# Dealing expert slots over the partitions of a gathered block instead of filling from partition 0

## The diff under test

A constant row `C_SLOT` holds, at each partition, the slot that lives there, and the one-hot of the slot is compared with this row instead of 0..127. Within a half of 64 partitions `partition_of` sends consecutive slots to different groups of four partitions. Ahead of it the slot is XORed with the low six bits of its column, and in single blocks (column below 64) odd slots move to the other half. VectorE has three more instructions for that on 32 (16 in layer 1) numbers per partition, and as many waits of its chain as before.

```diff
+C_SLOT = C_STEP + P
+C_FOLD = C_SLOT + P
...
+def partition_of(slot):
+
+    q = slot % HALF
+    lane = 4 * ((q ^ (q >> 3)) & 1) + ((q >> 1) & 3)
+    return slot - q + 32 * (q >> 5) + 4 * lane + ((q >> 3) & 3)
...
+    pack[:, C_SLOT + partition_of(p)] = p[None]
...
-                    link(V.tensor_scalar(sloti[1][:, n8, :], sloti[0][:, n8, :], IDS - 1, None, ALU.bitwise_and))
-                    link(V.tensor_scalar(sloti[2][:, n8, :], sloti[0][:, n8, :], 7, None, ALU.logical_shift_right))
-                    link(V.tensor_copy(slotc[:, n8, :], sloti[1][:, n8, :]))
+                    turn = slotp[:, n8, :].bitcast(I32)
+                    V.tensor_scalar(sloti[1][:, n8, :], sloti[0][:, n8, :], IDS - 1, None, ALU.bitwise_and)
+                    V.tensor_scalar(sloti[2][:, n8, :], sloti[0][:, n8, :], 7, None, ALU.logical_shift_right)
+                    link(V.tensor_scalar(turn, sloti[0][:, n8, :], 1, HALF - 1, ALU.logical_shift_right, ALU.bitwise_or))
+                    V.tensor_copy(slotc[:, n8, :], sloti[1][:, n8, :])
+                    link(V.scalar_tensor_tensor(turn, sloti[1][:, n8, :], PAIRS_AT, turn, ALU.bitwise_xor, ALU.bitwise_and))
+                    link(V.tensor_tensor(sloti[2][:, n8, :], sloti[2][:, n8, :], turn, ALU.bitwise_xor))
                     link(V.tensor_copy(slotp[:, n8, :], sloti[2][:, n8, :]))
...
-                    V.tensor_tensor(onep[i], cst[:, C_STEP:C_STEP + P].unsqueeze(1).to_broadcast([P, TOPK, P]),
+                    V.tensor_tensor(onep[i], cst[:, C_SLOT:C_SLOT + P].unsqueeze(1).to_broadcast([P, TOPK, P]),
                                     slotp[:, i, :].unsqueeze(2).to_broadcast([P, TOPK, P]), ALU.is_equal).then_inc(s["onehots"], 1)
```

More of the change, by code:

```diff
@@ L54 @@
 C_STEP = C_SEL + 32
-C_FOLD = C_STEP + P
+C_SLOT = C_STEP + P
+C_FOLD = C_SLOT + P
 C_ROW = C_FOLD + HALF
```

## The computation

```python
scores = sigmoid(h @ router_w)                    # h: 512 tokens in layer 0, 256 in layer 1; 1024 wide
top_e  = top_k(group_limited(scores + router_bias), 8)   # 8 of 64 experts for each token
gate   = scores[top_e] / scores[top_e].sum(-1) * 2.5
for each block of tokens of one expert e:
    hb  = silu(xb @ w1[e]) * (xb @ w3[e])         # w1, w3: 1024 x 256, w2: 256 x 1024, float32
    acc[tok] += (hb @ w2[e]) * gate
```

## Where the time went without the edit

| what | value |
|---|---|
| time, median of 3 runs | 2620.76 us (2618.77 to 2621.34) |
| span of the profiled execution | 2617.6 us |
| TensorE (PE) busy | 2484.3 us, 95% |
| VectorE (DVE) busy | 982.1 us, 38% |
| GpSimd (POOL) busy | 233.6 us, 9% |
| DMA moved | 733.84 MB, mean 280 GB/s |
| weight copies `arena<-in_w` | 405 of 1024 KB, median 16.9 us from issue to landing |
| token gathers by `idg` | 84, median 9.8 us to landing |
| result stores `results<-arena,ids` | 90, median 8.5 us to landing |
| chain that ended last | PE 69%, DMA 25%, DVE 4% |

### Its profile

One profiled execution on the slowest core, in us unless ns is written; L12 is line 12 of the kernel. 1 busy time (PEld: TensorE's weight loads), 2 busy tenths in 40 slices (PEclk: granted clock), 3 DMA queues, 4 the chain that ended last, 5 costly groups with the idle time before them and its releaser, 6 DMA issues.

```text
span 2617.6 us, 36012 instructions
## 1 busy us (share of the span) xinstructions
PE 2484.3 (95%) x12508; PEld 1680.1 (64%) x12508; DVE 982.1 (38%) x2221; ACT 525.7 (20%) x1167; POOL 233.6 (9%) x377
## 2 busy tenths in 40 slices
PE   7999999999999999999999799999998999999997
PEld 4878888888875455455545368778885544444443
DVE  1436624548167211111111286545717311111115
ACT  2234511325131111111111213234511000000000
POOL 0000000000000122111112000000000121111110
PEclk9999999999999999999999999999998999999999
DMA  9874445445365999999999674774453999999995
GB/s 329 266 231 142 146 135 166 146 148 173 129 231 208 379 420 409 418 414 394 413 415 398 266 260 147 243 238 153 145 172 112 366 412 396 401 394 395 388 383 235
DMA packets 293667, 733.84 MB, mean 280 GB/s; under 512 B 33366, under 2 KB 208606, under 8 KB 238352
## 3 DMA queue, kind: packets, MB, share of 16 engines
q1 hardware_dynamic: 267120, 681.78, 69.4%
q0 software_dynamic: 26400, 50.07, 5.0%
HBM read 725.62 MB, written 51.54 MB: 297 GB/s over the span
## 4 chain that ended last, share of the span: by engine, by line
PE 69%; DMA 25%; DVE 4%; SPq 1%; issue 1%; ACT 0%; DVEq 0%; ACTq 0%; POOLq 0%
DMA arena<-in_w 23%; PE psum L890 16%; PE psum L1175 14%; PE psum L1102 6%; PE psum L901 5%; PE psum L1317 3%; PE psum L916 3%; PE psum L1187 3%; PE psum L1137 2%; PE psum L1133 2%; PE psum L1355 2%; PE psum L771 1%; PE psum L753 1%; PE psum L1084 1%; PE psum L832 1%; DMA arena<-in_w_in 1%
## 5 line engine op out<-in xcount | busy, mean ns | idle before, releaser
L890 PE MATMUL psum<-arena 128*128 128x256 f32 x1984 | 445.6, 381 | 1.8 <-DMA arena<-in_w_in 1.0
L1175 PE MATMUL psum<-arena 128*128 128x512 f32 x832 | 381.1, 602 | 35.3 <-DMA arena<-in_w 35.3
L890 PEld LDWEIGHTS psum<-arena 128*128 128x128 f32 x1984 | 372.2, 190 | 60.7 <-issue 5.8
L1317 PE MATMUL psum<-arena 128*64 128x256 f32 (+1 forms) x2848 | 337.7, 382 | 21.7 <-DMA arena<-in_w 19.7
L1317 PEld LDWEIGHTS psum<-arena 128*64 128x64 f32 (+1 forms) x2848 | 213.4, 139 | 118.1 <-DMA arena<-in_w 15.8
L1175 PEld LDWEIGHTS psum<-arena 128*128 128x128 f32 x832 | 152.2, 193 | 197.7 <-issue 154.8
L1187 PE MATMUL psum<-arena 128*128 128x512 f32 x440 | 206.3, 612 | 5.9 <-DVE arena L2200 3.2
L1940 DVE SCALAR_TENSOR_TENSOR grow<-psum,par,grow 128x255 f32<-128x255 f32 (+1 forms) x304 | 136.1, 479 | 125.8 <-ACT grow L1531 120.2
L1102 PE MATMUL psum<-arena 128*128 128x256 f32 x768 | 173.2, 379 | 0.0
L2576 POOL DMA_INDIRECT results<-arena,ids x90 | 92.9, 1032 | 861.2 <-DVE arena L2474 469.9
L2474 DVE COPY arena<-psum 128x512 f32<-128x512 f32 x50 | 34.6, 691 | 342.3 <-PE psum L1187 195.3
(11 more groups left out here) (337 smaller groups left out, 2686.8 us busy)
## 6 DMA issues: line engine op xcount, KB each, us to landing
arena<-in_w SPq DMA_DIRECT2D x405, 1024.0 KB, 16.9
arena<-in_w_in SPq DMA_DIRECT2D x92, 1024.0 KB, 5.3
arena<-in_w_ada SPq DMA_DIRECT2D x32, 1024.0 KB, 7.9
arena<-results SPq DMA_DIRECT2D x24, 1024.0 KB, 9.9
arena<-in_w_br_ssm SPq DMA_DIRECT2D x24, 768.0 KB, 4.4
arena<-in_w_ada SPq DMA_DIRECT2D x8, 2048.0 KB, 14.9
arena<-cumulated SPq DMA_DIRECT2D x36, 384.0 KB, 4.2
arena<-in_w_br_four SPq DMA_DIRECT2D x12, 1024.0 KB, 5.2
```

Of the source, the lines that this page charges most:

```text
L890: last = mm(o[:, a, :], w[:, k, a * P:(a + 1) * P], rhs[:, k, :], start=k == 0, stop=k == ks - 1, skip_group_check=True)
L1175: last = mm(o.rearrange("p (a n) -> p a n", a=2), lhs(k), w[:, k, :, :], start=k == 0, stop=k == KD - 1)
L1317: last = mm(bank[0][c, a * FF:(a + 1) * FF], xTe[0][:, k, c], w13[b][:, k, a, :], start=k == 0, stop=k == KD - 1)
```

## Timing with the edit

Run time went down by 1.3%.

| | before | after |
|---|---|---|
| time, median | 2621.05 us (2618.77 to 2624.86, 4 runs) | 2588.09 us (2585.02 to 2589.85, 4 runs) |
| ratio | | 0.987 (95% interval 0.9858 to 0.9881) |
| span of the profiled execution | 2617.6 us | 2585.4 us |
| TensorE (PE) busy | 2484.3 us | 2481.9 us |

The kernel is 1.3% faster. TensorE does the same work in the same busy time; what went is waiting. The profile after, DMA queues (columns as in the earlier trace rows): the bytes are those of before, and the shares of the queues are within 0.4 points of them.

A forecast was written before the change was run, and what follows sets the result against it. In both MoE stages DMA and TensorE were taken to run nearly even, the gain bounded by TensorE's 55 us of waiting; 2620.8 us less 28 for layers 0 and 1, plus 1 for routing, gave 2594 us, range 2568 to 2618.

The forecast's parts named there:

- the longer routing chain: Routing, ahead of the first gather: three more small VectorE instructions in each layer, costing back about 1 us.
- a row's partition picks the DMA engine: Both MoE stages, gathered and stored rows: assumed, so filling from 0 up loads the engines of low partitions most.
- a weight copy ends with the slowest one: Weight copies, both MoE stages: the engine with most extra rows holds up the stage; no row read showed engines singly.
- TensorE's 55 us of waiting for weights: Both MoE stages: upper bound on the gain, from waits of 24.5 us in layer 0 and 30.5 in layer 1.
- layer 0 would give 8 us and layer 1 20 us: Expected gains by stage, about 8 and 20 us, entering the forecast as 28 us.
- the mis-sized term: Layer 1's gain, taken as about 20 us: share 0.96, fewer rows to move, idle engines, so more yield.
- the rows in excess: Slowest engine, both MoE stages: extra rows roughly estimated at 30 to 60 us, delaying weight copies by up to that.
- the sum: Whole kernel: 2620.8 - 28 + 1 = 2594 us.
- DMA share of 1.01: Layer 0's MoE stage: engines look full, so it should yield less than layer 1, about 8 us.

## Looking back

### Why the prediction was right

The prediction was 2594 us, a gain of 28 us less 1 us for the longer routing chain; measured were 2588.09 us against 2621.05.

The main cause of the outcome: sixteen groups of eight partitions (4k to 4k+3 and those 32 further on, in each half of 64) each have a share of the DMA of their own. Filling slots from partition 0 up gave the groups of low partitions far more token rows than the others (331 against 137 in layer 0, 248 against 24 in layer 1), so that weight copies, which go to all partitions, waited for the fullest group. Counted from the routing, the most loaded group held 331 rows in layer 0 and 248 in layer 1, where even shares are 256 and 128; the change brought 270 and 150. TensorE's wait for weights fell from 55.0 to 21.2 us, and the span by 32.2 us.

That it is the load of the groups, and not the scattering of rows as such, was shown both ways. With the rows permuted so that each group kept its count, the kernel took 2620.95 us against 2622.24 for the kernel before. With the same rows crowded into fewer groups (394 and 318 rows on the fullest) it took 2666.46 us. With odd slots moved to the other half alone it took 2612.12 us, and with the dealing inside each half alone 2607.57 us.

One thing stays open. These two parts lowered the fullest group of layer 0 from 331 to 315 and to 298 rows, and layer 0 gained nothing that shows from either, while layer 1 gained 11.9 and 12.4 us. In layer 1 201, 193 and 150 rows on the fullest group gave back 11.9, 12.4 and 24.5 us; in layer 0 that less load gives time back rests on the whole change alone.

Point by point:

- The prediction assumed that a row's partition picks the DMA engine and that a weight copy ends with the slowest one. The runs bear out the grouping and that the most loaded group sets the pace. What they do not tell apart is whether the engine itself or the port of on-chip memory behind it is what the rows crowd: both would go by the same groups. The Trainium skill, "DMA: Bandwidth & Descriptors", section "The descriptor swizzle", gives the engine of a partition for a transfer to all 128 as 8 × (p >> 6) + ((p >> 2) & 7), which makes the same groups. The ratios 0.9996 (groups kept) and 1.0168 (groups crowded) agree with it for indirect copies that skip rows.
- It bounded the gain by TensorE's 55 us of waiting for weights, and held that layer 0 would give 8 us and layer 1 20 us. It gave no working for the two numbers between nothing and the bound, so how close the 8 us came is partly luck. The traces show 7.6 us and 24.5 us from the first to the last step. Layer 1 was the mis-sized term, by 4.5 us: its wait was almost used up, since in 2060 to 2490 us TensorE waited only 4.8 us for weights, where 2060 to 2520 us of before held 27.6.
- It called the rows in excess worth 30 to 60 us in each stage. By count and by the 0.34 us that a row's gather and store take on one engine (the queue's share of 5.0% of 16 engines, spread over some 12,200 row moves, is 0.17 us a move), the most loaded group stood 75 rows above the mean in layer 0 (25 us) and 120 in layer 1 (41 us). The range was too high for layer 0, but the sum did not use it.
- It held that layer 0 would yield less because its DMA share of 1.01 looked full on all engines. It did yield less, but the engines were not evenly full: by count the groups held from 137 to 331 rows there. What limits layer 0, as far as these readings go, is the total rate: it was near the top already, and of the 24.5 us that TensorE waited for weights there 15.2 are left after the change, while layer 1 went from 30.5 to 6.1. Its five windows from 900 to 1400 us averaged 412 GB/s before (420, 412, 414, 400, 415) and 417 after (420, 417, 419, 411, 419), and no window of 100 us read of any kernel went above 421. Scaling 625.0 us by 412.2/417.2 gives 7.5 us less, as measured, which is no second proof, since the bytes are the same. In layer 1 the four windows from 2100 to 2500 us rose from 397 to 419 GB/s.
- TensorE is the other limit. Where weights are there in time, the issues of steps with a pair follow each other at 23.92 to 23.95 us in both layers, before and after; in layer 1 after, 20 intervals between steps take 489.8 us, 24.5 us on average, so 11 us at most are left there.
- It put the longer routing chain at about 1 us. It costs less. The timeline of VectorE in layer 0 after, from the subtraction to the last cast, with the added operations at L2322, L2324 and L2325:

```profile
812.13 0.18 DVE L2318 TENSOR_SCALAR sloti<-arena 128x32 int32<-128x32 f32 x1
812.35 0.18 DVE L2320 TENSOR_SCALAR sloti<-sloti 128x32 int32<-128x32 int32 x1
812.44 0.17 DVE L2321 TENSOR_SCALAR sloti<-sloti 128x32 int32<-128x32 int32 x1
812.53 0.17 DVE L2322 TENSOR_SCALAR arena<-sloti 128x32 int32<-128x32 int32 x1
812.74 0.18 DVE L2323 CAST arena<-sloti 128x32 f32<-128x32 int32 x1
812.83 0.19 DVE L2324 SCALAR_TENSOR_TENSOR arena<-sloti,arena 128x32 int32<-128x32 int32 x1
813.05 0.19 DVE L2325 TENSOR_TENSOR sloti<-sloti,arena 128x32 int32<-128x32 int32 x1
813.28 0.18 DVE L2326 CAST arena<-sloti 128x32 f32<-128x32 int32 x1
```

  This takes 1.33 us. Before, it ran from 812.83 to 813.88 us, 1.05 us: three instructions more cost 0.28 us, since operations without a wait between them start 0.09 us apart and those with one 0.22 us.

### What to carry to other kernels

Where an indirect copy moves only some of a block's rows, count the filled rows by group of partitions, not the bytes: beside large copies that go to all partitions, the most loaded group set the pace here. Dealing the slots out costs a few small integer operations if the table of indices is built by a one-hot anyway. The gain ends where the total rate is flat or where the compute engine no longer waits, so read both for each stage before counting on it.

### What the runs showed of the hardware that was not expected

A DMA share near 1 does not say that the load is even. In the window of 1000 to 1100 us it stood at 1.01 before and after, at 412 and 417 GB/s, while the groups of that layer held from 137 to 331 rows before. Over the windows the share fell with the rate, but less: from 1.02 at 420 GB/s to 0.94 at 376 with the rows crowded, 8% for 10%. The rate, held against the 420 GB/s of the best stretches, told the loss more plainly.

A row in excess on the most loaded group does not cost the same both ways, if rows are counted over a whole stage. Added rows cost 0.32 us each in both layers (19.9 us for 63 and 22.1 us for 70 with the rows crowded); rows taken away gave 0.25 us in layer 1 (24.5 us for 98) and 0.12 us in layer 0 (7.6 us for 61). Part of that lies in the counting: taking the fullest group of each step and adding these up, layer 1 goes from 248 rows to 318 crowded and to 180 with the change, which is 0.32 and 0.36 us a row. In layer 0 (346, 400 and 293) the two prices stay apart, at 0.37 and 0.14 us. No run tells which count is the right one.

The gathers themselves hardly told of it: the median from issue to landing was 9.8 us before, 9.4 us after and 10.2 us with the rows crowded.
